# High products first, low products after, in each tile of the experts' gate and up

### What does this kernel compute?

```python
def expert_choice(xn, w_router, w_eg, w_eu, w_ed):
    ...
    C = CAPACITY_FACTOR * T // N_EXPERTS
    xt = xn.reshape(T, D)
    aff = jax.nn.softmax((xt @ w_router).astype(jnp.float32), axis=-1)
    gate, idx = lax.top_k(aff.T, C)
    xe = xt[idx]
    h = jax.nn.silu(jnp.einsum('ecd,edf->ecf', xe, w_eg)) * jnp.einsum('ecd,edf->ecf', xe, w_eu)
    ye = jnp.einsum('ecf,efd->ecd', h, w_ed) * gate[..., None].astype(xn.dtype)
    out = jnp.zeros((T, D), xn.dtype).at[idx.reshape(-1)].add(ye.reshape(-1, D))
    return out.reshape(B, S, D)
```

### Which lines change?

In each part of a step, the eight products with the weights' high part are issued first, and then the eight with the low part. Before, they took turns for each k. The operands, sizes, number of products and the semaphores are the same; the stop flag is on the same product, the last.

```diff
                         for part in range(2):
                             bank = 2 * (q % 2) + part
+                            tile = [slice((8 * part + k) * P, (8 * part + k + 1) * P) for k in range(KT)]
                             for k in range(KT):
-                                tile = slice((8 * part + k) * P, (8 * part + k + 1) * P)
-
-                                pe.matmul(ps[:, bank, 0:2 * CAP], wh[:, q % AHEAD, tile],
+                                pe.matmul(ps[:, bank, 0:2 * CAP], wh[:, q % AHEAD, tile[k]],
                                           xsplit[:, k, :, :].rearrange("p s t -> p (s t)"), start=k == 0, stop=False)
-                                mm = pe.matmul(ps[:, bank, CAP:2 * CAP], wl[:, q % AHEAD, tile], xsplit[:, k, 0, :],
+                            for k in range(KT):
+                                mm = pe.matmul(ps[:, bank, CAP:2 * CAP], wl[:, q % AHEAD, tile[k]], xsplit[:, k, 0, :],
                                                start=False, stop=k == KT - 1)
                         mm.then_inc(w_used, 1)
```

### What did one profiled run look like?

One profiled execution on the slowest core, in us unless ns is written; L12 is line 12 of the kernel. 1 busy time (PEld: TensorE's weight loads), 2 busy tenths in 40 slices (PEclk: granted clock), 3 DMA queues, 4 the chain that ended last, 5 costly groups with the idle time before them and its releaser, 6 DMA issues. The chain is left out here.

```text
span 3264.1 us, 46120 instructions
## 1 busy us (share of the span) xinstructions
PE 3080.3 (94%) x17704; PEld 2751.0 (84%) x17704; DVE 1898.6 (58%) x2801; ACT 1471.7 (45%) x2006; POOL 164.2 (5%) x212
## 2 busy tenths in 40 slices
PE   5999999899999999659999999999999999999993
PEld 4888889855877878549999999999999999999993
DVE  5242332334344343867777777777777777777773
ACT  4232223123333234235655565555555555655552
POOL 0101010000000000010000000001000000000000
PEclk9999999999999999769999999999999999999997
DMA  5222121212333433346777777777767776777664
GB/s 175 80 77 81 66 87 38 92 33 70 96 91 90 129 129 116 110 133 239 241 248 232 238 243 244 232 250 245 242 225 250 247 249 233 246 233 247 233 214 170
DMA packets 470001, 562.71 MB, mean 172 GB/s; under 512 B 14523, under 2 KB 383419, under 8 KB 469788
## 3 DMA queue, kind: packets, MB, share of 16 engines
q1 hardware_dynamic: 459004, 526.15, 47.8%
q0 software_dynamic: 10912, 35.40, 4.3%
HBM read 517.31 MB, written 44.19 MB: 172 GB/s over the span
## 5 line engine op out<-in xcount | busy, mean ns | idle before, releaser
L1550 PE MATMUL ps<-xsplit,wh 128*128 128x384 f32 x4096 | 1168.8, 360 | 2.2 <-DVE xsplit L1646 2.2
L1552 PE MATMUL ps<-xsplit,wl 128*128 128x192 f32 x4096 | 1026.6, 251 | 0.0
L1639 DVE TENSOR_TENSOR wl<-raw,wh 128x2048 fp32r<-128x2048 f32 x384 | 876.9, 2284 | 94.0 <-ACT wh L1596 92.9
L1596 ACT ACTIVATE wh<-raw 128x2048 fp32r<-128x2048 f32 x384 | 734.1, 1912 | 329.3 <-PE ps L1574 303.4
L1552 PEld LDWEIGHTS ps<-xsplit,wl 128*128 128x128 f32 x4096 | 783.9, 191 | 0.6
L1550 PEld LDWEIGHTS ps<-xsplit,wh 128*128 128x128 f32 x4096 | 770.7, 188 | 3.2 <-issue 2.6
L1610 ACT ACTIVATE low<-ps 128x384 f32<-128x384 f32 x256 | 126.0, 492 | 435.4 <-PE ps L1552 435.4
L1655 DVE TENSOR_TENSOR gu<-ps,low 128x384 f32<-128x384 f32 x256 | 142.8, 558 | 220.9 <-ACT low L1610 220.9
L1115 DVE TENSOR_TENSOR glow<-graw,ghigh 128x1024 fp32r<-128x1024 f32 x72 | 88.1, 1225 | 235.6 <-ACT ghigh L1071 235.6
L1569 PE MATMUL ps<-wh,hsplit 128*128 128x512 f32 x512 | 201.0, 392 | 0.0
L1573 PE MATMUL ps<-wh,hsplit 128*128 128x512 f32 x512 | 199.5, 390 | 0.0
(11 more groups left out here) (223 smaller groups left out, 4545.1 us busy)
## 6 DMA issues: line engine op xcount, KB each, us to landing
raw<-in_w_exp_gate_dram SPq DMA_DIRECT2D x128, 1024.0 KB, 5.6
raw<-in_w_exp_up_dram SPq DMA_DIRECT2D x128, 1024.0 KB, 7.8
raw<-in_w_exp_down_dram SPq DMA_DIRECT2D x128, 1024.0 KB, 6.1
graw<-in_w_gate_dram SPq DMA_DIRECT2D x96, 256.0 KB, 2.9
wraw<-in_w_in_dram SPq DMA_DIRECT2D x21, 1024.0 KB, 5.1
graw<-in_w_four_br_dram SPq DMA_DIRECT2D x24, 384.0 KB, 3.5
xin<-in_x_dram SPq DMA_DIRECT2D x12, 512.0 KB, 3.8
xres<-in_x_dram SPq DMA_DIRECT2D x12, 512.0 KB, 3.5
```

Of the source, the lines that this page charges most:

```text
L1550: pe.matmul(ps[:, bank, 0:2 * CAP], wh[:, q % AHEAD, tile], xsplit[:, k, :, :].rearrange("p s t -> p (s t)"), start=k == 0, stop=False)
L1552: mm = pe.matmul(ps[:, bank, CAP:2 * CAP], wl[:, q % AHEAD, tile], xsplit[:, k, 0, :], start=False, stop=k == KT - 1)
L1596: act.activation(cut_part(wh, q), raw_part(q), ACT.Copy).then_inc(w_high, 1)
L1639: dve.tensor_tensor(cut_part(wl, q), raw_part(q), cut_part(wh, q).bitcast(F32), ALU.subtract).then_inc(w_cut, 1)
```

### What were the times without the change?

| what | value |
|---|---|
| median of three runs | 3261.97 us |
| the profiled execution | 3265.93 us, span 3264.1 us |
| TensorE busy (PE) | 3080.3 us, 94% |
| weight loads (PEld) | 2751.0 us, 84% |
| VectorE, ScalarE busy | 1898.6 us (58%), 1471.7 us (45%) |
| granted TensorE clock, 2000 to 3000 us | 1.00 of full speed |

### What was expected?

The prediction took TensorE's own instruction pace to bound the experts: regrouped, eight high products at 0.176 us and eight low ones at 0.108 keep 0.284 us a pair, with no wait moved, so 3262 us, between 3248 and 3300.

### Faster or slower?

The kernel needs nearly the same time, 0.25% more.

The changed kernel takes 3272.26 us (median of 20 runs), the kernel before, run beside it, 3263.26 us: a ratio over all runs of 1.0025, interval 1.0018 to 1.0032. The medians lie 9.0 us apart: a slowdown that is small and clear of noise.

What follows compares the result with a forecast made beforehand.

Steps and rivals of the forecast that it cites:

- The forecast's step that held: TensorE's expert products: each costs its columns plus 0.014 to 0.018 us, or the load behind it, about 0.108 us, whichever is longer.
- no wait moves: Around the experts' products: TensorE idles 2.2 us in all, and waits for a tile's last product stay the same.
- at most 0.002 us a pair either way, 8 us: High and low product pairs: bound on the change from regrouping, 8 us over 4,096 pairs.
- The step that did not: Regrouped high and low products: each interval depends only on its own product and one equal load, keeping 0.284 us a pair.
- The term that was mis-sized: Low products in a row: each held up to 0.108 us by the load behind it, eight costing 8 x 0.108.
- The high products' term: High products of 384 columns in a row: each hides a load, eight costing 8 x 0.176 us.
- The way to slower that was feared: High and low pairs: two loads of 0.142 us bind unless alternating; 139 us more, 3401 us; chance of any slowdown 0.30.

### Why was the prediction right in kind and short by a term?

**The cause.** Grouping slowed the kernel from 3263.26 to 3272.26 us, because low products in a row run at the pace of their weight loads, and that pace is a little slower than what a low product costs between two high ones. A part is the sixteen products of gate or of up in one step, and there are 512. Per part, from the mean distances between the starts of neighbouring loads, each booked on the product that has the load behind it: the eight low ones went from 8 x 108.3 = 866 ns to 108.3 + 110.8 + 6 x 111.7 = 889 ns, up 23; the eight high ones from 8 x 176.1 = 1409 to 180.0 + 175.8 + 181.7 + 5 x 173.3 = 1404 ns, down 5. The net 18 ns times 512 parts is 9.1 us, and 9.0 were measured. That steady high products take only 173.3 ns would have paid the 23 ns back; the three slow ones behind the low run took nearly all of it. The records show the hold-up itself: in either kernel eight loads a part start some 19 to 26 ns later than the product ahead of them, held up by the load before, and the other eight 2 to 4 ns later.

**That the load sets it is shown.** In the grouped kernel, low products of 128 columns instead of 192 changed nothing (3271.82 us; the starts of the loads agree to 0.1 ns), while low weights of half the size took 74.5 us off it (3197.72 us), and most of it from the products that had a half load behind them: 85 to 91 ns against 111 to 112 for the two with a whole one. With high and low in turns, the same half loads gave 3.8 us (3259.76 us), since a whole load stood behind each low product as ever. That products adding twice in a row to the same PSUM columns were the cause is excluded: with sixteen high products and then sixteen low ones the kernel took 3268.96 us, and 3268.66 us when these low ones changed bank each time.

**The forecast's step that held.** That a product costs its columns plus a little, or the load behind it, whichever is longer, was read from the starts before the change, and the runs bear it out to within some 8 ns a product. So does "no wait moves": TensorE's idle time ahead of the high products is 2.2 us in both profiles, and the split of the weights takes 2283 and 2284 ns. From this came "at most 0.002 us a pair either way, 8 us", and 0.0022 us a pair was measured, 9 us, just past that bound. The single figure forecast, 3262 us, was no difference at all.

**The step that did not.** "Each interval depends only on its own product and one load of equal size" is not so. The same high product with the same load behind it takes 173.3 to 181.7 ns, and the same low one 108.3 to 111.7, by what was issued before it. Two terms come of this; one was mis-sized and the other was missing. That the time came out so near the forecast was in part luck: in this change the missing one nearly cancels.

**The term that was mis-sized.** The load floor was taken as 0.108 us for low products in a row. That number came from the transposes of the next expert's tokens, where 13 loads take 1.41 us. But there each load starts 1 to 2 ns behind the transpose ahead of it: the transposes were the pace, and those rows do not show how fast loads follow one another. Why their 108.5 ns comes so near the loads' floor no run shows; as evidence for the sum it was luck. The loads of the experts' weights are recorded at 190 ns against 140 and come every 111.7 ns in a row. The prediction named the difference in kind and then did the sum with 0.108 all the same: six low products a part at 3.4 ns and one at 2.5 are 23 ns, 12 us in all. The high products' term was 176 ns for all, in fact 175.5 in the mean against 176.1 before, which gave 2.4 us back.

**A second term was not in the sum at all.** High products behind low ones are slow, in sum 2.8 ns over their steady 173.3 behind one low product, 7.5 behind two, 17.5 behind eight. In turns there are eight such returns a part (22 ns), in groups of eight one (18 ns), so for this change it nearly cancels. It does not for others: two high and two low products in turns have less than half of the grouped kernel's low behind low (10 ns a part against 23) and more for returns (30 ns), and took 3271.68 us; sixteen high and then sixteen low have 25 and 9 ns and took 3268.96 us. The two terms together put these two kernels 17.8 x 512 ns = 9.1 and 11.1 x 512 ns = 5.7 us over the kernel before; 8.6 and 5.9 were measured. With half loads the return costs 10 ns instead of 18, so part of it comes from the loads. Why it shows at the first and third product and hardly at the second stays open, as does why loads in a row settle at 111.7 ns and not 108.3: no run here changed that pace except by the loads' size.

**The way to slower that was feared did not exist.** The prediction's strongest rival, loads of 0.142 us each that even out only when long and short products alternate, would have given 3401 us. Loads in a row come every 0.112 us.

**How a page and the trace compare.** The Trainium skill, "TensorE: Matmul & The Clock Gate", section "LDWEIGHTS (loading the stationary operand)", gives the time of a load as its number of columns divided by 1.2 GHz, which is 106.7 ns for 128 columns, an estimate by that page. The trace has 108.3 ns between high products and 111.7 ns in a row: near, and the step from the one to the other is what made this kernel slower. The Trainium skill's same page, section "Back-to-back issue gap", says that "the per-MM spacing is set by *both* ops"; the two half-load runs and the narrow one agree. Its formula for the isolated gap of one product, columns over 2.4 GHz and 2.5 ns more, would give 162.5 ns for 384 columns, an estimate by that page; the trace has 173.3 for the steady ones with a whole load behind them, so the measured number is the one to use here.

### What carries over to other kernels?

When every product has its own weight load, compare each product's columns with one load: here a product of 192 columns lasted as long as the load behind it, one of 384 hid it. Order moves little then (here 0.25%), but putting short products in a row makes the loads the pace and adds a few ns to each, and some more when long ones return, so here turns were the best order of the four that ran. What pays is to take loads away behind short products: there halving them was worth 2%, while fewer columns were worth nothing. (Both of these kernels leave a part of the low correction out; they price a term and are no replacement.) To price a load, read the starts of loads of the same type and shape, and only where they start clearly later than the product ahead of them; the recorded durations (190 ns for one every 112) and the busy sums do not tell it.

### What did the runs show of the hardware that was not expected?

- The cadence repeats to 0.1 ns over hundreds of parts, so differences of 2 ns a product can be read from one trace, although single runs of one kernel differ by 5 us and more. The gate and up stretches compared were at a granted clock of 1.00, the level of 2.4 GHz.
- A product of 192 columns with a 64-column load behind it takes 85 to 91 ns, 5 to 11 ns over its 80 ns of columns at 2.4 GHz; one of 384 columns takes 173.3 ns in a row, 13 over its 160.
- The extra time behind a run of short products falls on the first and third long one (180 and 182 ns), little on the second (176), and not on the later ones (173.3).
- In the kernels with whole loads alone, of loads that are held up by the load before them the first comes 108.3 ns behind it, the second in a row 110.8 and each further one 111.7, whether 128 or 192 columns stream past meanwhile.
